# ScalarE's two issues of the second causal shift are moved behind the third turned tile of a hybrid attention and convolution block

### What is the reference?

```python
def _short_conv(b_gate, c_gate, h, conv_w):
    u = c_gate * h
    up = jnp.pad(u, ((0, 0), (CONV_K - 1, 0), (0, 0)))
    S = u.shape[1]
    conv = sum(conv_w[i] * up[:, i:i + S] for i in range(CONV_K))
    return b_gate * conv
...
        return gi[..., 0:1] * o_c + gi[..., 1:2] * o_s + gi[..., 2:3] * o_w
...
        mixed = jnp.concatenate([_rmsnorm(conv_out, gn_conv_g[l]), _rmsnorm(nsa_out, gn_nsa_g[l])], axis=-1)
        h = h + mixed @ w_out[l]

        u2 = _rmsnorm(h, norm2_g[l])
        h = h + (jax.nn.silu(u2 @ w_gate[l]) * (u2 @ w_up[l])) @ w_down[l]
    return _rmsnorm(h, norm_f_g)
```

### What was edited?

In ScalarE's program the wait for `uh` (`u_ok` at 2) and the two DMA issues of the shift by two move from in front of the loop over the 28 turned tiles to behind the third tile's `pthi` in it. No instruction is added or removed.

```diff
+SHIFT_AT = 2
...
             hi_to("o00")
-            act.wait_ge(u_ok, 2)
-            shift(act, u2, 2)
-            shift_halo(act, u2, 2)
-
             wait_lo(act, ("r", pieces_of("cb")[-1]))
             for kt in range(N_KT):
                 probs_hi(kt)
+                if kt == SHIFT_AT:
+                    act.wait_ge(u_ok, 2)
+                    shift(act, u2, 2)
+                    shift_halo(act, u2, 2)
                 if kt in OUT_AT:
                     hi_to("o00", 1 + OUT_AT.index(kt))
```

### What did one profiled run look like?

The page is one execution under the profiler, slowest core; times in us unless marked ns, Lnnn a source line. Parts: engine busy times, 40 slices in busy tenths (PEclk is TensorE's granted clock), DMA queues, the critical chain, the costliest instruction groups (busy, mean ns, idle before and its releaser), DMA issues.

```text
span 298.9 us, 4091 instructions; the slowest of 8 cores (289.9 to 298.9 us)
## 1 busy us (share of the span) xinstructions
PE 272.2 (91%) x1465; PEld 228.1 (76%) x1465; DVE 218.4 (73%) x303; ACT 180.6 (60%) x288; POOL 99.7 (33%) x73
## 2 busy tenths in 40 slices
PE   3998499999999999999389989979999999999990
PEld 3888289999988956557278878758888888888980
DVE  2899989412383086784567874999999999988934
ACT  5888323133005455865176686879887878886833
POOL 0869999319500955566809300000000000000000
PEclk9999969999999979999959999999999999999997
DMA  6984114795599694846592992688999999999402
GB/s 157 314 278 117 36 35 104 210 274 135 160 263 309 152 289 180 205 129 176 170 272 78 280 296 105 193 243 261 281 335 329 331 322 340 315 324 339 184 1 70
DMA packets 23644, 64.23 MB, mean 215 GB/s; under 512 B 3525, under 2 KB 6341, under 8 KB 23624
## 3 DMA queue, kind: packets, MB, share of 16 engines
q1 hardware_dynamic: 23184, 63.44, 70.1%
q10 hardware_dynamic: 440, 0.54, 0.6%
HBM read 60.81 MB, written 0.52 MB: 205 GB/s over the span
## 4 chain that ended last, share of the span: by engine, by line
PE 76%; DVE 11%; DMA 4%; issue 3%; ACT 2%; SPq 1%; ACTq 1%; DVEq 0%
PE psum L961 18%; PE psum L963 17%; PE psum L962 17%; PE psum L1088 5%; DVE xBlo L1386 4%; PE psum L1142 4%; PE psum L1198 3%; PE psum L1063 3%; DMA raw<-w_s 2%; PE psum L1213 2%; PE psum L1214 2%; DMA halo_low<-halo_in 2%; PE psum L1222 2%; DVE rstd L1392 2%; SPq L499 1%
## 5 line engine op out<-in xcount | busy, mean ns | idle before, releaser
L699 ACT ACTIVATE rhi<-raw 128x1024 fp32r<-128x1024 f32 (+1 forms) x83 | 84.9, 1050 | 32.8 <-PE psum L963 30.5
L1366 DVE TENSOR_TENSOR rlo<-raw,rhi 128x1024 fp32r<-128x1024 f32 x70 | 82.5, 1221 | 3.8 <-ACT rhi L699 2.1
L593 POOL TENSOR_TENSOR rlo<-raw,rhi 128x1024 fp32r<-128x1024 f32 (+1 forms) x21 | 49.6, 2375 | 44.3 <-ACT rhi L699 32.8
L961 PE MATMUL psum<-rhi,vhi 128*128 128x512 f32 (+1 forms) x96 | 36.4, 380 | 1.3 <-issue 1.3
L963 PE MATMUL psum<-rhi,vlo 128*128 128x512 f32 (+1 forms) x96 | 35.8, 372 | 0.0
L962 PE MATMUL psum<-rlo,vhi 128*128 128x512 f32 (+1 forms) x96 | 35.7, 372 | 0.0
L1626 DVE TENSOR_TENSOR ptlo<-psum,pthi 128x512 fp32r<-128x512 f32 (+1 forms) x28 | 18.8, 687 | 9.8 <-ACT pthi L857 9.4
L961 PE MATMUL psum<-xBhi,wshi 128*128 128x320 f32 x64 | 21.1, 329 | 5.3 <-DVE xBlo L1386 5.3
L857 ACT ACTIVATE pthi<-psum 128x512 fp32r<-128x512 f32 (+1 forms) x28 | 16.3, 606 | 14.4 <-PE psum L1198 8.0
L961 PEld LDWEIGHTS psum<-rhi,vhi 128*128 128x128 f32 x96 | 18.1, 188 | 5.0 <-ACT vhi L905 2.1
L1413 DVE TENSOR_TENSOR tmp<-psum,rstd 128x640 f32<-128x640 f32 (+1 forms) x10 | 6.9, 710 | 20.5 <-PE psum L963 20.5
(11 more groups left out here) (239 smaller groups left out, 634.5 us busy)
## 6 DMA issues: line engine op xcount, KB each, us to landing
raw<-w_gate SPq DMA_DIRECT2D x22, 512.0 KB, 12.4
raw<-w_up SPq DMA_DIRECT2D x22, 512.0 KB, 12.3
raw<-w_d SPq DMA_DIRECT2D x22, 512.0 KB, 18.1
raw<-w SPq DMA_DIRECT2D x8, 512.0 KB, 6.9
raw<-w_o SPq DMA_DIRECT2D x8, 512.0 KB, 6.0
raw<-x_b SPq DMA_DIRECT2D x8, 320.0 KB, 4.7
raw<-w_s SPq DMA_DIRECT2D x8, 256.0 KB, 6.0
raw<-w_q SPq DMA_DIRECT2D x4, 512.0 KB, 6.6
```

The lines of the kernel that those rows point to most:

```text
L593: pool.tensor_tensor(dst, raw_of(p, n), as_f32(hi), ALU.subtract).then_inc(lo_pool, 1)
L699: act.activation(dst, raw_of(p, n), ACT.Copy).then_inc(w_hi, 1)
L961: pe.matmul(out, s_hi, m_hi_, start=start, stop=False)
L1366: dve.tensor_tensor(dst, raw_of(p, n), as_f32(hi), ALU.subtract).then_inc(lo_dve, 1)
```

### What were the times without the change?

| | |
|---|---|
| time, median of 3 runs | 301.92 us (300.49 to 301.95) |
| profiled execution's own time | 300.76 us |
| its span, slowest core (core 4) | 298.9 us |
| spans of cores 0 to 7 | 294.9, 290.2, 289.9, 297.6, 298.9, 298.6, 297.7, 295.5 us |
| busy shares | PE 91%, DVE 73%, ACT 60%, POOL 33% |
| chain that ended last | PE 76%, DVE 11%, DMA 4%, issue 3% |
| ACT's idle time before `pthi` (L857) | 8.0 us by PE's turned tiles, and once 6.4 us |

### Faster or slower?

The edit saved 0.68% of the run time.

The kernel took 299.15 us (median of 20 runs, 297.84 to 313.40), against 301.99 us for the kernel before (median of 20). In some executions the cores of one die show a lower granted clock and the time is some per cent longer; the medians hold such runs, the ratios leave them out. The ratio is 0.9932, with a 95% interval of 0.9906 to 0.9957: faster by 0.7%, or 2.1 us (1.3 to 2.8). The predicted time of 298.9 us was near. The gain of 3.0 us behind it was too large: it lies just outside that interval.

The account below looks back on a forecast made before the run. TensorE was taken to set the pace, its first product held up by VectorE's first remainder. 2.26 + 1.1 - 0.4 = 3.0 us off 301.9 gave 298.9 us, between 297.2 and 300.7.

Parts of the forecast that it names:

- this step: Before the first softmax product: VectorE's first remainder starts near 147.45 instead of 149.71, taking 2.26 us off the path.
- a small wait for the fourth: Softmax tiles: the fourth rounded tile begins only when the issues end; 0.4 us taken off for TensorE waiting on it.
- The term for the clock: Behind TensorE's first product: idle time of 3.8 instead of 6.09 us loses 1.7 instead of 2.8 us, saving 1.1 us.
- the shift and the sum that needs it land as before: Behind the third tile: the two issues keep their time, so shift and sum do not move; no loss booked.
- The allowance for ScalarE's pace: Softmax tiles: ScalarE ahead by only 1.45 us, since the fourth rounded tile follows the issues; 0.4 us taken off.
- nearly all of the gain reach the end: Later stages: they are TensorE's with little idle time, so nearly all of 3.0 us was expected at the end.
- the full queue of weight transfers: Part of the strongest way to no gain: only 1 us or less survives these transfers, giving 301.0 us; same 0.15.

Follow-up runs that it names:

- the repetition: The kernel after, not edited, run again on another chip than its first runs: ratio 0.9918 (0.9889 to 0.9946) to the kernel before on the same chip.

### Why the prediction came near, and which of its terms missed

**What made the kernel faster.** TensorE's first product of values comes 2.36 us sooner after its turned tiles: its idle time fell from 6.09 to 3.73 us on the cores that end late. This is the main cause of the measured gain. ScalarE used to stand at a wait for a small product (`uh`, the convolution's values for the two tokens ahead) and then issue two DMA copies for 1.6 us before it rounded the first turned tile. Now it rounds three tiles inside that wait, so VectorE's first remainder follows `uh` at once. The prediction had this as 2.26 us, and this step is right in place and size.

**Three tiles were enough, one was not.** The prediction put the issues behind the third tile and feared only a small wait for the fourth. That holds: VectorE makes its first remainders from tiles that are ready. With the issues behind the first tile instead, the first product was just as early, but VectorE waited 1.62 us for the second tile, and the stretch from the first product to the output projection took 32.56 us, 0.45 us more than with three tiles; less the work lost to the clock it was 29.83 us, where it is 29.3 us without such a wait. The kernel was then no faster than before (ratio 1.0002, 0.9959 to 1.0045), but not from this alone: its stage was still 1.1 us shorter, and three of the four late cores lost 1.0 to 1.9 us near the end, behind late weights. Two tiles were not tried.

**The term for the clock missed.** The prediction took 1.1 us back from the clock, because an idle time of 3.8 us would lose 1.7 us of work where one of 6.1 us had lost 2.8. Measured on the cores with those idle times, the kernel before lost 2.0 us (1.7 to 2.5), and the kernel after 1.8 us (1.4 to 2.8) in one profiled execution and 2.4 us in another. Over all profiled executions with these idle times and the issues in either of the two places, nine cores that idled 6.1 us lost 2.1 us on average, and nineteen that idled 3.7 us lost 2.2 us. The term is about zero. There were two errors. The 2.8 us came from the mean clock of a window of 6 us times its length, on one core, though TensorE was idle at the start of that window; by busy time that core lost 2.5 us. And that core was the worst of five: three others with the same idle time of 6.1 us lost 1.7 to 1.8 us, as much as the one that idled 3.65 us. With a long idle time a part of the low clock falls on the idleness itself and costs nothing; with the shorter one it falls on work. The clock itself was worth something only when the idle time was filled: with 28 unread turns in it, the granted clock stayed at 1.00 on every core, and the stretch from the first product to the output projection took 29.67 us, against 31.44 us in the same kernel without the filling (both with two of GpSimd's remainders moved out of the way, as told below).

**A term was missing.** Between the first product and the output projection the kernel gave back 0.8 us: 31.30 us before, 32.11 and 32.09 us after, in two profiled executions. The prediction had the shift and the sum that needs it land as before, and did not ask what VectorE, now earlier, would meet there. A part of the 0.8 us is such a new collision. VectorE comes to its first sum into `nsa` 2 us earlier and finds GpSimd at two remainders of weights, bound to the landing of the shift and so not earlier at all. The sum, 0.43 us before, took 1.35 to 2.50 us on four of the five late cores, and TensorE waited up to 1.6 us for what hangs on it; on the fifth, which had lost 2.8 us to the clock and so came later, it took 0.42 us. The stretch less the lost work grew by 1.0 us per core in one execution and by 0.4 us in the other, where the clock took the other 0.4 us. With the two remainders put ahead of GpSimd's wait, the sum took 0.42 us on every core and the loss in the stage was gone; the same edit in the kernel before gained nothing (ratio 1.0014, 0.9980 to 1.0048). In the time of the whole kernel the removal could not be seen: 0.9925 (0.9892 to 0.9958), against 0.9932 for the change alone. The slowest of eight cores sets the time, and with the remainders ahead each of the two slowest had lost time elsewhere: one 3.0 us to the clock, and both 1.5 to 2.1 us near the end, where one of them had ScalarE waiting 1.64 us for a transfer of weights and TensorE idle for 1.82 us behind it.

The Trainium skill, SBUF — State Buffer, section "Who interferes with whom", says that a VectorE instruction with two inputs in SBUF contends with a GpSimd instruction that reads SBUF, that the port pair they share is an exclusive lock, and that the order of issue decides which of them is blocked. The trace agrees: the sum has both inputs in SBUF, started while GpSimd's second remainder ran and ended 0.28 us after it. So did every one of the 25 such sums over 0.45 us in the eight profiled executions (0.28 or 0.29 us after a remainder).

**The allowance for ScalarE's pace.** The prediction took off 0.4 us because the fourth rounded tile starts behind the issues. Where there was no collision and the clock was low for a while, the stretch less the lost work was 29.3 us both before and after, so this cost nothing. At full clock throughout it was 29.67 us, or 0.4 us more, but TensorE's idle gaps in it were no longer (0.75 us, against 0.77 us at the low clock), so no wait for ScalarE is seen there either; what the 0.4 us are stays open.

**The sum as measured.** 2.36 us off the idle time and 0.8 us given back (in the first execution 1.0 us to the collision less 0.15 us from the clock, in the second 0.4 us to each): 1.55 us in this stage, against 3.0 us predicted for it. The prediction had nearly all of the gain reach the end. In the first execution it does: from the output projection on, TensorE took 109.7 us on every core, as on seven of eight before. In the repetition the two slowest cores took 1.4 and 0.9 us more there. Delays over half a microsecond in this last part stood on 0 to 5 of the eight cores of a profiled execution, in kernels with and without the change, so they are not shown to be its doing. They go with late weights: on all 19 such cores ScalarE had waited 3.1 to 5.4 us in sum for pieces of weights in the 19 us up to there, and no core where this sum was under 3.0 us had such a delay. The prediction had named the full queue of weight transfers as a danger to the gain. The kernel gained 2.1 us (1.3 to 2.8), and in the repetition 2.5 us (0.9918, 0.9889 to 0.9946). That the median of 299.15 us lies so near 298.9 is in part luck: the two medians (301.99 and 299.15) differ by 2.8 us, more than the ratio of the runs gives, and the stage gave half of what was forecast for it. The 1.55 us of the stage lie inside the interval of the first measurement and just below that of the second (1.6 to 3.3 us), so up to a microsecond may have come from elsewhere; that stays open. In the repetition the mean span of all cores fell by 1.8 us (296.8 to 295.0), that of the slowest by 2.3 us.

### What carries over to other kernels?

An engine that must wait for something and then issue transfers should stand there only after it has made what its neighbours need for the time of the wait and the issues; here three tiles were enough and one was not. Do not book the low clock in proportion to the idle time: count the busy time inside the low windows, on every core, and see where the low clock falls. When one engine gets ahead and another stays tied to a transfer, look for the places where the two now meet, here a 0.4 us sum that became 2.4 us. Before a gain in one stage is sought in the time of the whole kernel, compare the later stages core by core as well: here they differed by up to 2.1 us.

### What did the runs show of the hardware?

The same small product `uh` takes 0.74 us or 2.71 us, by what GpSimd does when it starts. Timelines of the kernel before, core 2 and then core 4:

```profile
138.95 0.74 DVE L1613 SCALAR_TENSOR_TENSOR uh<-halo_in,inv_halo 2x512 f32<-2x512 f32 x1
139.22 5.04 POOL L593 TENSOR_TENSOR rlo<-raw,rhi 128x1024 fp32r<-128x1024 f32 x2 [1.42 <-ACT rhi L699]
```

```profile
141.77 5.12 POOL L593 TENSOR_TENSOR rlo<-raw,rhi 128x1024 fp32r<-128x1024 f32 x2 [1.42 <-ACT rhi L699]
```

On core 2 the halo landed early and `uh` was ahead of GpSimd's remainders. On core 4 it started at 144.72, within them, and took 2.71 us, to 0.54 us past their end. The same holds on all 64 cores of the eight profiled executions: `uh` took 0.74 us on the nine where it started while GpSimd had nothing running, and on the other 55 it ended 0.54 us after the GpSimd instruction that it had started in. The recorded time of a VectorE instruction thus holds its wait for GpSimd, so it looks busy and not idle. These 2 us stand in front of the first product both before and after the change; no run takes them away.

An idle time of TensorE of 3.7 us cost as much work at the low clock (1.4 to 3.2 us over all runs) as one of 6.1 us (1.7 to 2.9 us), and cores of one execution with equal idle times differed by up to 1.6 us. With 0.7 us of idle time left, no core lost any. The two levels seen were 0.50 and 1.00 of the granted clock, 1.2 and 2.4 GHz. The Trainium skill, TensorE: Matmul & The Clock Gate, section "What's actually happening", describes the low level as the default that activity releases. The trace agrees as far as it goes: the clock rose again while TensorE was at work (0.80 in 152 to 154 us on core 5, after a mean of 0.50).
